# First layer of the compressed keys and values: from plain fp32 matmuls between the retention steps to split stream chunks inside the first projection

### What is the reference?

```python
def compress(t, pe, w1, w2):              # t: [B, 512, 2, 64]; w1: [2048, 256]; w2: [256, 64]
    Nc = (S - CMP_BLOCK) // CMP_STRIDE + 1                       # 31
    cidx = np.arange(Nc)[:, None] * CMP_STRIDE + np.arange(CMP_BLOCK)[None, :]
    blocks = t[:, cidx] + pe[None, None, :, None, :].astype(t.dtype)
    flat = blocks.transpose(0, 1, 3, 2, 4).reshape(B, Nc, G, CMP_BLOCK * Dh)
    return jax.nn.silu(flat @ w1) @ w2
...
    proj = h @ w_in[l]
    rq, rk, rv, rg, nq, nkv, ngl, ng = jnp.split(proj, offsets, axis=-1)
    ...
    ret = retention(...) * silu(rg)
    att = nsa(...)          # kc = rotary(compress(k_c, ...)), vc = compress(v_c, ...)
```

### Which lines change?

The first layer becomes eight stream chunks (LAYER, four for the keys and four for the values, 128 x 1024 each), which pass through the same slots and splits as the other weights. They stand between the last token and gate chunks of the first projection, which now has 40 chunks. The roles of the operands are turned: the flattened blocks are stationary and the weights move with 256 columns. The blocks are split into high and low parts (`FHL`, four half tiles, on ScalarE and VectorE), 62 + 62 columns side by side. One matmul holds both parts (124 stationary columns) against `WH`, a second one the high part alone (62 columns) against `WL`: three split terms in two matmuls, 64 matmuls in all. The two halves of the result lie on different partitions; ScalarE copies them to `HS`, and four fp32 matmuls with a stacked identity (`STACK`) add them and turn them back ahead of the retention steps. The activation and its table load follow there, ahead of step 0. The load of `w1` over GpSimd's queue is gone, as is the tile that held it.

```diff
-D_P1, D_P2, D_F1, D_D1, D_P5, D_P6, D_F2, D_D2, D_PP, D_PG = 0, 32, 40, 84, 108, 132, 140, 184, 208, 210
-N_DENSE = 218
+N_HID = 8
+D_P1, D_P2, D_F1, D_D1, D_P5, D_P6, D_F2, D_D2, D_PP, D_PG = 0, 40, 48, 92, 116, 140, 148, 192, 216, 218
+N_DENSE = 226
...
-P1_KIND = [GATE] * 4 + [ROT] * 8 + [TOK] * 4 + [ROT] * 4 + [CMP] * 2 + [ROT] * 2 + [TOK] * 4 + [GATE] * 4
+P1_KIND = ([GATE] * 4 + [ROT] * 8 + [TOK] * 4 + [ROT] * 4 + [CMP] * 2 + [ROT] * 2 + [TOK, LAYER] * 4
+           + [GATE, LAYER] * 2 + [GATE, LAYER, LAYER, GATE])
...
-        W1 = at("W1", OFF_U, [P, 2, 16, HID])
...
+        FHL = [[at(f"FHL{kv}{half}", OFF_T + tile * 2 * KB, [P, 8, 2, 2 * NC], F32R) for half, tile in enumerate(tiles)]
+               for kv, tiles in enumerate(((0, 8), (10, 4)))]
+        HS = at("HS", OFF_T + 6 * 2 * KB, [P, 2, HID])
+        STACK = at("STACK", OFF_T + 7 * 2 * KB, [P, 2 * NC])
...
# SyncE
+                if d in LAYER_AT:
+                    kv, q = divmod(LAYER_AT[d], 4)
+                    source = a["w1"][kv, :, 4 * q:4 * q + 4, :].rearrange("p l h -> p (l h)")
...
# GpSimd
-            pool.wait_ge(mm, D_P2)
-            for kv in range(2):
-                fetch(W1[:, kv, :, :], a["w1"][kv], (w1_here, w1_rest)[kv])
...
# ScalarE
+            def flat_hi(kv, half):
+
+                wait(act, E["k_flat"], 8 * (kv + 1))
+                wait(act, E["q_lo"], 14 if (kv, half) != (0, 0) else 8)
+                wait(act, E["fl"], 2 if (kv, half) == (1, 1) else 0)
+                E["fh"].mark(f(FHL[kv][half][:, :, 0, :], FC[kv][:, 8 * half:8 * half + 8, :, :].rearrange("p l g n -> p l (g n)"), ACT.Copy))
...
+                if d == 22:
+                    flat_hi(0, 0)
+                if d in (25, 26, 27):
+                    flat_hi((d - 24) // 2, (d - 24) % 2)
...
+                elif kind == LAYER and LAYER_AT[d] % 4 == 3:
+                    kv = LAYER_AT[d] // 4
+                    wait(act, E["fl"], 4)
+                    E["layer"].mark(f(HS[0:4 * NC, kv, :], bank[0:4 * NC, 0:HID], ACT.Copy))
...
+            wait(act, E["cmp_h"], 1)
+            E["cmp_silu"].mark(f(HIDT[:, :, :, :], B[7][:, 0:256].rearrange("p (a b n) -> p a b n", a=2, b=2)[:, :, :, 0:62], ACT.Silu))
+            table_set(EXP_LN_SET)
             for m in range(18):
...
-                if m == 13:
-                    wait(act, E["cmp_h"], 1)
-                    E["cmp_silu"].mark(f(HIDT[:, :, :, :], B[7][:, 0:256].rearrange("p (a b n) -> p a b n", a=2, b=2)[:, :, :, 0:62], ACT.Silu))
-                    table_set(EXP_LN_SET)
...
# VectorE
+            def flat_lo(kv, half):
+
+                wait(dve, E["fh"], 2 * kv + half + 1)
+                E["fl"].mark(tt(FHL[kv][half][:, :, 1, :], FC[kv][:, 8 * half:8 * half + 8, :, :].rearrange("p l g n -> p l (g n)"),
+                                FHL[kv][half][:, :, 0, :], ALU.subtract))
...
# TensorE
+            def layer_chunk(d):
+
+                kv, q = divmod(LAYER_AT[d], 4)
+                out = bank_of("p1", d)
+                wait(pe, E["fl"], 2 * kv + q // 2 + 1)
+                pe.wait_ge(w_lo, d + 1)
+                for n in range(4):
+                    flat = FHL[kv][q // 2][:, 4 * (q % 2) + n, :, :].rearrange("p a n -> p (a n)")
+                    mat(out[0:4 * NC, 0:HID], flat, wtile(WH, d, n, HID), start=q + n == 0, stop=False, skip_group_check=True)
+                    ins = mat(out[0:2 * NC, 0:HID], flat[:, 0:2 * NC], wtile(WL, d, n, HID), start=False, stop=q + n == 6,
+                              skip_group_check=True)
+                ins.then_inc(mm, 1)
...
-            def compress_hidden(part):
-
-                kv, hf = part // 8, part // 4 % 2
-                for lp in range(4 * (part % 4), 4 * (part % 4) + 4):
-                    ins = mat(B[7][:, (2 * kv + hf) * 64:(2 * kv + hf) * 64 + 62], W1[:, kv, lp, hf * P:(hf + 1) * P],
-                              FC[kv][:, lp, :, :], start=(lp == 0), stop=(lp == 15))
-                return ins
+            wait(pe, E["layer"], 2)
+            wait(pe, E["fl"], 5)
+            for kv in range(2):
+                for hf in range(2):
+                    ins = mat(B[7][:, (2 * kv + hf) * 64:(2 * kv + hf) * 64 + 2 * NC], HS[0:4 * NC, kv, hf * P:(hf + 1) * P],
+                              STACK[0:4 * NC, :], start=True, stop=True)
+            E["cmp_h"].mark(ins)
...
-                if 5 <= m < 13:
-                    pe.wait_ge(w1_here if m < 9 else w1_rest, 16)
-                    compress_hidden(2 * m - 10)
-                    ins = compress_hidden(2 * m - 9)
-                    if m == 12:
-                        E["cmp_h"].mark(ins)
```

More of the change, by code:

```diff
@@ L63, with numbered @@
 SLOTS = 4
-ROT, TOK, GATE, CMP = "rot", "tok", "gate", "cmp"
-P1_KIND = [GATE] * 4 + [ROT] * 8 + [TOK] * 4 + [ROT] * 4 + [CMP] * 2 + [ROT] * 2 + [TOK] * 4 + [GATE] * 4
+ROT, TOK, GATE, CMP, LAYER = "rot", "tok", "gate", "cmp", "layer"
+P1_KIND = ([GATE] * 4 + [ROT] * 8 + [TOK] * 4 + [ROT] * 4 + [CMP] * 2 + [ROT] * 2 + [TOK, LAYER] * 4
+           + [GATE, LAYER] * 2 + [GATE, LAYER, LAYER, GATE])
+def numbered(kind):
+    return {d: n for n, d in enumerate(d for d in range(len(P1_KIND)) if P1_KIND[d] == kind)}
+TOK_AT, GATE_AT, LAYER_AT = numbered(TOK), numbered(GATE), numbered(LAYER)
 def build(nc, a):
@@ L215, in build @@
         const_here, tabs_here, x_here, x_rest, pos_here = sem("const_here"), sem("tabs_here"), sem("x_here"), sem("x_rest"), sem("pos_here")
-        x_again, w1_here, w1_rest, decay_here, w2_here = sem("x_again"), sem("w1_here"), sem("w1_rest"), sem("decay_here"), sem("w2_here")
+        x_again, decay_here, w2_here = sem("x_again"), sem("decay_here"), sem("w2_here")
         bias_here, bias_rest, x_saved, ple_here, out_done = sem("bias_here"), sem("bias_rest"), sem("x_saved"), sem("ple_here"), sem("out_done")
@@ L257, in plan_banks @@
             n, gates = 0, 0
-            for d in range(32):
+            for d in range(D_P2):
                 bank = n if d < 8 else n % 4
@@ L266, in plan_banks @@
                     use("p1", d, bank, E["k_flat"], 8 * (d - 20 + 1))
+                elif P1_KIND[d] == LAYER:
+                    kv, q = divmod(LAYER_AT[d], 4)
+                    if q > 0:
+                        uses["p1", d] = (layer_bank, None)
+                        continue
+                    layer_bank = bank
+                    use("p1", d, bank, E["layer"], kv + 1)
                 n += P1_KIND[d] != TOK
@@ L295, in build @@
             "ret_s ret_p ret_hi ret_lo ret_pv gn_x gn_c gn_sq gn_g gn_v gn_ln gn_std gn_m gn_hi gn_lo "
-            "cmp_h cmp_silu cmp_dup cmp_kv cmp_kh cmp_kl cmp_bd cmp_st cmp_sc cmp_s cmp_sub cmp_exp cmp_p cmp_t cmp_tc "
+            "cmp_h fh fl layer cmp_dup cmp_kv cmp_kh cmp_kl cmp_bd cmp_st cmp_sc cmp_s cmp_sub cmp_exp cmp_p cmp_t cmp_tc "
             "gate_cols "
@@ L303, in build @@
         E["x_rstd"] = Event("", E["silu_c"], 1)
+        E["cmp_silu"] = Event("", E["layer"], 2)
         E["x_pair"], E["clock"] = Event("", E["converted"], 1), Event("", E["x_stats"], KT)
@@ L321, in build @@
         Q_RING = [T[8], T[9], T[6], T[7]]
-        ROT_AT = [d for d in range(32) if P1_KIND[d] == ROT]
+        ROT_AT = [d for d in range(D_P2) if P1_KIND[d] == ROT]
         P1_ROT = {d: r for r, d in enumerate(ROT_AT)}
@@ L434, in load @@
                         w = TAIL if part == 2 else 1024
-                        sp.dma_start(RAW[:, slot, 0:w], a["stream"][d0 + 3 * m + part, :, 0:w]).then_inc(raw_here[slot], 16)
+                        sp.dma_start(RAW[:, slot, 0:w], a["stream"][d0 - N_HID + 3 * m + part, :, 0:w]).then_inc(raw_here[slot], 16)
                         return
-                source = d + 12 if d < 4 else d - 4 if d < 16 else d
-                sp.dma_start(RAW[:, slot, :], a["stream"][source]).then_inc(raw_here[slot], 16)
+                if d in LAYER_AT:
+                    kv, q = divmod(LAYER_AT[d], 4)
+                    source = a["w1"][kv, :, 4 * q:4 * q + 4, :].rearrange("p l h -> p (l h)")
+                elif d >= D_P2:
+                    source = a["stream"][d - N_HID]
+                elif d >= 24:
+                    source = a["stream"][20 + TOK_AT[d] if d in TOK_AT else 24 + GATE_AT[d]]
+                else:
+                    source = a["stream"][d + 12 if d < 4 else d - 4 if d < 16 else d]
+                sp.dma_start(RAW[:, slot, :], source).then_inc(raw_here[slot], 16)
             def load_pair(k):
@@ L739, in _ @@
                     hi_of_weights(d + 4)
-                elif 12 <= d + 3 < 32:
+                elif 12 <= d + 3 < D_P2:
                     hi_of_weights(d + 3)
@@ L770, in _ @@
                     wait(act, E["ada_dot"], ADA if d >= 28 else 0)
-                    E["gates"].mark(f(RG[:, d // 16, d % 4, :], bank[:, :], ACT.Silu))
-                elif kind == TOK and d % 4 == 3:
+                    E["gates"].mark(f(RG[:, GATE_AT[d] // 4, GATE_AT[d] % 4, :], bank[:, :], ACT.Silu))
```

(28 more changed lines are left out.)

### What does the profiler show before the change?

The page is one execution under the profiler, slowest core; times in us unless marked ns, Lnnn a source line. Parts: engine busy times, 40 slices in busy tenths (PEclk is TensorE's granted clock), DMA queues, the critical chain, the costliest instruction groups (busy, mean ns, idle before and its releaser), DMA issues.

```text
span 1495.3 us, 22059 instructions
## 1 busy us (share of the span) xinstructions
PE 1448.3 (97%) x8520; PEld 1224.3 (82%) x8520; DVE 830.1 (56%) x1458; ACT 685.8 (46%) x1303; POOL 204.4 (14%) x320
## 2 busy tenths in 40 slices
PE   7999999899999999999999999989999999999997
PEld 5878876778988888888898777769988888888996
DVE  6878647776644444432275577673754444522474
ACT  5375536676532222221354566676532222321563
POOL 0000001444210000000140222541300000000221
PEclk9999999999999999999999999999999999999999
DMA  9434530004033233333404221503133333332321
GB/s 357 152 125 141 175 150 10 2 2 170 1 113 95 91 95 98 98 99 99 141 15 155 71 60 40 170 18 97 43 98 98 98 97 93 104 100 92 120 85 57
DMA packets 42164, 146.71 MB, mean 98 GB/s; under 512 B 4689, under 2 KB 7137, under 8 KB 41698
## 3 DMA queue, kind: packets, MB, share of 16 engines
q1 hardware_dynamic: 38002, 128.99, 26.9%
q0 software_dynamic: 3072, 15.71, 2.9%
q10 hardware_dynamic: 1008, 0.89, 0.2%
HBM read 141.39 MB, written 4.19 MB: 97 GB/s over the span
## 4 chain that ended last, share of the span: by engine, by line
PE 85%; DVE 7%; ACT 4%; issue 2%; DMA 2%; POOL 0%; SPq 0%; DVEq 0%; ACTq 0%; POOLq 0%
PE B L286 22%; PE B L288 22%; PE B L287 22%; PE CROW_P L286 3%; PE CROW_P L288 3%; PE CROW_P L287 3%; PE B L1822 3%; PE B L2058 1%; ACT T L633 1%; PE CROW_P L1901 1%; DVE AL L1413 1%; DMA X<-in_x 1%; PE CROW_P L1801 1%; ACT AH L633 1%; DMA RAW<-in_stream 1%
## 5 line engine op out<-in xcount | busy, mean ns | idle before, releaser
L286 PE MATMUL B<-UH,WH 128*128 128x512 f32 (+1 forms) x1008 | 374.0, 371 | 5.6 <-DVE WL L1130 4.7
L288 PE MATMUL B<-UH,WL 128*128 128x512 f32 (+1 forms) x1008 | 371.8, 369 | 0.0
L287 PE MATMUL B<-UL,WH 128*128 128x512 f32 (+1 forms) x1008 | 371.8, 369 | 0.0
L633 ACT ACTIVATE WH<-RAW 128x1024 fp32r<-128x1024 f32 x174 | 182.6, 1052 | 150.5 <-DMA RAW<-in_stream 148.4
L286 PEld LDWEIGHTS B<-UH,WH 128*128 128x128 f32 x1008 | 190.0, 188 | 38.6 <-issue 5.7
L287 PEld LDWEIGHTS B<-UL,WH 128*128 128x128 f32 x1008 | 190.0, 188 | 32.0
L288 PEld LDWEIGHTS B<-UH,WL 128*128 128x128 f32 x1008 | 189.9, 188 | 31.7
L1130 DVE TENSOR_TENSOR WL<-RAW,WH 128x1024 fp32r<-128x1024 f32 x94 | 116.1, 1239 | 130.9 <-ACT WH L633 130.7
L1494 DVE TENSOR_TENSOR WL<-RAW,WH 128x1024 fp32r<-128x1024 f32 x80 | 98.1, 1226 | 76.5 <-ACT WH L633 73.7
L633 ACT ACTIVATE T<-B 128x256 f32<-128x256 f32 (+5 forms) x186 | 86.4, 465 | 102.3 <-PE B L288 58.1
L525 POOL TENSOR_TENSOR T<-T,T 128x256 f32<-128x256 f32 x60 | 55.2, 920 | 542.5 <-ACT T L633 541.6
(11 more groups left out here) (421 smaller groups left out, 3150.4 us busy)
## 6 DMA issues: line engine op xcount, KB each, us to landing
RAW<-in_stream SPq DMA_DIRECT2D x202, 512.0 KB, 3.6
WADA<-in_w_ada SPq DMA_DIRECT2D x8, 1024.0 KB, 12.1
RAW<-in_stream SPq DMA_DIRECT2D x16, 384.0 KB, 3.3
W<-in_w POOLq DMA_DIRECT2D x2, 2048.0 KB, 11.8
X<-in_x SPq DMA_DIRECT2D x2, 1024.0 KB, 11.3
WADA<-in_w_ada SPq DMA_DIRECT2D x1, 2048.0 KB, 9.7
DECAY<-in_decay POOLq DMA_DIRECT2D x1, 2048.0 KB, 10.3
X<-in_x POOLq DMA_DIRECT2D x2, 1024.0 KB, 8.5
```

The source lines that it names most:

```text
L286: nc.tensor.matmul(out, lh, rh, start=start, stop=False, **kw)
L287: nc.tensor.matmul(out, lh, rl, start=False, stop=False, **kw)
L288: return nc.tensor.matmul(out, ll, rh, start=False, stop=stop, **kw)
L633: return nc.scalar.activation(out, in_, func, **kw)
```

### How long did it take before?

| | before |
|---|---|
| median of 3 runs | 1496.27 us |
| the profiled execution | 1497.11 us |
| its span | 1495.3 us |
| TensorE busy (PE) | 1448.3 us, 97% |
| TensorE weight loads (PEld) | 1224.3 us, 82% |
| VectorE busy (DVE) | 830.1 us, 56% |
| ScalarE busy (ACT) | 685.8 us, 46% |
| GpSimd busy (POOL) | 204.4 us, 14% |
| chain that ended last | PE 85%, DVE 7%, ACT 4%, issue 2%, DMA 2% |
| DMA | 146.71 MB, mean 98 GB/s |

### What happened to the run time?

The kernel needs nearly the same time, 0.47% more.

The kernel after the change takes 1504.78 us (median of 5 runs, 1504.49 to 1506.15), the kernel before 1496.51 us (median of 5, 1496.05 to 1498.65). The ratio of the runs is put at 1.0047 with a 95% interval of 1.0036 to 1.0058: about 7 us slower (5.4 to 8.7 us); the medians differ by 8.3 us, which lies inside. The profiled execution took 1506.15 us, 9.0 us more than that of before (1497.11 us).

A forecast was written before the change was run, and what follows sets the result against it. The prediction took VectorE's 16.18 us to bind the retention steps once TensorE's 14 us left; 11 to 12 us saved against 7.5 + 0.9 + 4 = 12.4 us added meant nearly nothing: 1495.5 us, range 1490.5 to 1500.5.

The forecast's parts named there:

- no change as the likeliest case: Whole kernel: time within 0.2% of before, chance 0.40, against 0.33 for faster and 0.27 for slower.
- What the retention steps give back: Retention steps, 206 to 236 us: about 14 us of TensorE work leaves, VectorE's 16.18 us then bind; 10 to 13 us won.
- The TensorE terms: First projection: 64 matmuls of 256 columns add 7.5 us, summing with the identity stack some 0.9 us.
- Three waits of about 1 us: First projection's later chunks: TensorE waits about 1 us three times; with VectorE and the decay load, 3 to 5 us.
- a path of 5.9 us between a freed slot and a split chunk: First projection: load released at 164.39 us, VectorE ends at 170.29, 5.9 us later, against 5.0 us of TensorE work between.
- a surcharge on a wait for loads: First projection: VectorE, busy 10.57 of 14 us, and the decay table's load raise the three waits to 3 to 5 us.
- 12.4 us added less 11 to 12 us saved: Whole kernel: 7.5 + 0.9 + 4 us added against 11 to 12 us saved, nearly nothing, within some 4 us either side.
- The strongest way to slower: Token chunks: eight more VectorE splits starve TensorE for 7 us, retention steps give only 10 us; near 1501 us; slower 0.27.

### Why was the prediction wrong?

Forecast were 1495.5 us, a range of 1490.5 to 1500.5 us, and no change as the likeliest case. The kernel took 1504.78 us, 0.47% (0.36 to 0.58%) slower.

**The main cause.** The change took 10.3 us out of the retention steps and put 17.5 us into the first projection (52.5 us from the first 280-column token matmul to the first retention score, 35.0 us before). Of these 17.5 us, 7.5 us are the 64 new matmuls, 1.0 us the summing with the identity stack, 6.8 us pauses of TensorE between chunks, and 1.6 us a token chunk at half clock; 0.6 us are small differences. The pauses come with the eight chunks: each keeps TensorE for only 0.94 us and asks for a full 512 KB load, a rounding of 1.06 us and a subtraction of 1.22 us. With the chunks in another order and the decay table loaded later, the recorded waits fell from 5.7 to 2.0 us and the kernel came to 1.0011 (1.0002 to 1.0021) times the kernel before, in place of 1.0047. By these ratios, each of which is known to 1 to 2 us, that pair of edits gives back 5.4 us of the 7; neither did so alone (1.0043 with the order, 1.0028 with the late table).

**What the retention steps give back was sized right; what binds them was named by half.** The forecast was that VectorE would bind them and that 10 to 13 us of TensorE's 14 us would be won, 11 to 12 us in the sum. The trace shows 10.3 us, with 3.4 us of the stretch at half clock, and 11.8 us (41.2 in place of 53.0 us) in the run with only the table loaded later, which had no such dip there. In the eight steps that had held the first layer, 30.2 us became 18.45 us. VectorE was busy 15.9 us of these, but TensorE's own other work there is about 16 us (30.2 less 14 us of first-layer matmuls), and the forecast did not count it as a limit. In the 16 us from 226 to 242 us, where VectorE was busy 13.93 us, three quarters of the chain that ended last lie on TensorE and 9% on VectorE. So the runs show that two engines with 16 us of work each, which hand it to each other, need 18.45 us; they do not show that VectorE alone binds. With nearly all first-layer matmuls left out of the kernel before, it took 1490.74 us against 1498.57 us, 7.8 us less, with 10.3 us of the steps at half clock; the eight steps themselves, at full clock, were 10.0 us shorter. So the 14 us are not won in full.

**The TensorE terms were right.** 64 matmuls of 256 columns were put at 7.5 us; a layer chunk of eight takes 0.94 us, 7.5 us for all. The stack took 1.0 us against 0.9 us.

**The step that failed is the size and the make-up of the waits.** Three waits of about 1 us were derived from a path of 5.9 us between a freed slot and a split chunk, and put at 3 to 5 us in sum. They were 6.8 us.

The path was misread in the trace of before. The high part that ScalarE began at 168.25 us belongs to chunk 28 of the stream (counted from 0), and the low part that VectorE began at 169.06 us, with which the 5.9 us end, belongs to chunk 27. VectorE takes chunks in order, and the low part of chunk 28 ran from 171.66 to 172.89 us, 2.4 us after its high part was ready and 8.5 us after the release. So the delay in VectorE's queue that caused two of the three waits stood in that trace already, and in the sum it had no term of its own. By luck 5.9 us is close to the path without that delay, 5.8 us, as it was measured once in the run with only the table loaded later.

Of the three waits none has the cause that the forecast gave them:
- The first (1.65 us) was VectorE's own order. The chunk's high part was ready at 163.4 us, the low part was begun at 168.49 us, behind the rotation of an earlier chunk. It was as late before the change, 5.8 us after the first 280-column matmul in both kernels, but two token chunks (6.2 us) covered it there, and a token and a layer chunk (4.0 us) do not. With the low part put ahead of the rotation, this wait was gone.
- The second (1.91 us) was VectorE's queue too: the high part was ready at 171.95 us, the low part began at 174.87 us, behind the low part of the chunk before, that of the block split and a gate dot of 1.22 us. With the dots moved away it was still 1.81 us, as the block split, which waits for ScalarE, stood there as before; some 0.8 us of these, an estimate from the end of the high part, would have stayed for the load.
- The third (2.09 us) was the decay table: the layer chunk released 0.7 us ahead of that 2 MB load took 10.4 us to arrive, not 3.9 us. With the table later there was a wait of 1.05 us instead, and that one is of the kind forecast: it follows from a layer, a token and a layer chunk that are 5.0 us of work against 5.8 us.

The forecast had named VectorE's load (10.57 of 14 us busy) and the decay load, but as a surcharge on a wait for loads. A share of busy time could not tell it: the price lies in what stands ahead of the subtraction in the queue, and in what that waits for. The Trainium skill says in "PSUM — Partial Sum Buffer", section "Engine vs sequencer instructions", that the queues of ScalarE, VectorE and GpSimd are strictly first in, first out. The trace agrees: 5.1 us passed between a ready high part and its subtraction, while VectorE took what stood ahead or waited for it. In "DMA: Bandwidth & Descriptors", section "Issuing engines are not separate DMA queues", the Trainium skill says that DMAs run on the same 16 engines and interleave, whichever engine started them. The 10.4 us of a 512 KB load beside the GpSimd-issued table agree with it.

**A term was missing: the clock behind a pause.** The pause of 1.9 us at 174 to 176 us was followed by TensorE at half clock (1.2 GHz; the granted clock of the stretch is 0.51) from 176.6 to 180.1 us, and the token chunk there took 4.7 us in place of 3.1 us. A second such stretch, 221.0 to 224.4 us, lies in the first retention steps, which start with pauses; without one these steps took 41.2 to 41.5 us, with it 42.7 us. Together about 3 us that the sum did not hold.

**The sum and the forecast did not agree either.** 12.4 us added less 11 to 12 us saved is 0.9 us more than before, which is 1497.2 us, and not the 1495.5 us that were forecast. Beside the 1497.2 us, the two stretches came out 6.2 us worse: 2.8 us by the waits, 1.6 us by the half-clock token chunk, 1.2 us by the retention steps (with their half clock) and 0.6 us by the rest.

**The strongest way to slower was named and came true in part.** It put VectorE's starving of TensorE at 7 us and the retention gain at 10 us, near 1501 us (its terms add up to 1501.7 us). Both sizes were right, though a third of the starving was the decay load's. Its terms make 5.4 us; the two stretches measured 17.5 less 10.3, 7.1 us before rounding, and the difference is the half-clock token chunk. The rest of the 9.0 us between the two profiled executions is the start of the program: the first 161 us differ by 2.6 us, with TensorE at half clock in parts of the time from 9.4 to 29.9 us (mean granted clock 0.75, 1.00 before) and from 91 to 95 us, in code that the change leaves as it was. The same stretches stand in the run without the first-layer matmuls, whose code there is that of before, and not in the run with only the table loaded later, whose code there is that of after. So this is not put down to the change, and about 7 us by the ratio of the runs fits the remaining 6.4 us. How often each kernel meets these stretches was not measured.

**What stays open.** With the waits at 2.0 us the projection still took 48.9 us, 13.8 us more than before: 7.5 us of matmuls, 1.0 us of summing, 2.7 us of pauses by the distance between starts, 1.6 us of half clock and 1.0 us of small differences. The retention steps gave back 11.5 us, and the kernel was still 1.6 us slower. By these numbers the change would win about 2 us with no pause and no half clock in the projection, an estimate that no run reached: an attempt to clear VectorE's queue further made new waits (2.91 us behind a moved dot, 3.58 us for the decay table), and took 1503.19 us.

### What carries over to other kernels?

Work moved off a busy engine earns only what the rest leaves free: here about 14 us of matmuls were worth 11.8 us in their eight steps, as VectorE and TensorE itself each kept about 16 us of work there. Work that goes into a weight stream costs more than its matmuls when its chunks are short. Before placing a chunk, follow its load, its rounding and its subtraction each through its own engine's queue, and ask what stands ahead of each and what that waits for, and which other load is in flight then. When two rows of a trace are joined to one path, check that both belong to the same chunk, by counting them from a point that both engines share. A delay that costs nothing before the change can be covered by exactly the work that the change makes shorter. And count a pause of TensorE in a dense stage with the half-clock stretch that may follow it.

### What did the runs show of the hardware that was not expected?

- A 512 KB load that mostly lands within 3.4 to 5.2 us took 10.3 us when a 2 MB load was issued on another queue 0.7 us behind it. In the kernel before, one issued 1.0 us ahead of the same 2 MB load landed after 3.7 us, and one issued 2.1 us behind it after 8.8 us. Being first by 0.7 us did not protect the load; each case is one load.
- Half clock follows pauses, though not always: in the kernel after, one of three waits of about 2 us had a half-clock stretch behind it. In the run in which the decay table came late and VectorE's order was changed with the chunks in the order of the change, 2.8 us of waiting at the start of the retention steps was followed by 10.3 us at half clock (217.0 to 227.3 us, mean granted clock 0.52), and those steps took 47.2 us in place of 41.2 us; of the 6 us, 1.9 us are the longer wait itself (2.79 in place of 0.92 us).
- The kernel before itself spread over 1496.47 to 1501.73 us in 20 runs on one chip, at mean clocks of 0.988 to 0.996; half-clock stretches in the first 40 us come and go between runs of unchanged code. Differences of 0.1% need more than a pair of profiles here.
